# Mixture-of-experts kernel on one core: how the first expert pair's slots are filled, and where the sorted gather stands

## The chip, the cores and the metric

The kernel runs on one core of a Trainium2 chip. The metric is the device time of one execution in microseconds, the median of three runs. One further execution was taken by the hardware profiler; every row shown comes from that one. PE is TensorE (matmuls), DVE is VectorE, ACT is ScalarE, POOL is GpSimd, and SP is SyncE, whose queue issues the weight transfers.

## The reference

A trunk of two layers over 256 tokens of width 1024, all in float32. Each layer has a mixer (attention) with a residual and then a mixture of experts with a residual. The change lies in the second:

```python
def hier_moe(xn, w_rg, b_rg, w_re, b_re, w_gate, w_up, w_down):
    ...
    g_sel = jnp.argmax(g_logits, axis=-1)              # one of 4 groups
    ...
    top_w, top_i = lax.top_k(p_e, EXPERT_TOPK)         # 2 of the group's 8 experts
    ...
    y = jnp.zeros_like(xt)
    for e in range(N_EXPERTS):                         # 32
        h = jax.nn.silu(xt @ w_gate[e]) * (xt @ w_up[e])
        y = y + combine[:, e:e + 1] * (h @ w_down[e])
```

Each token counts for two of 32 experts; for the others `combine` is zero. All experts' weights (32 x 3 x 1024 x 512 floats, 201 MB a layer) have to be read.

## The kernel before

**Tokens.** The 256 tokens are two tiles of 128 (`t` = 0, 1). `xn[:, t]` holds a tile with tokens on partitions; `xT` holds the same turned, for the router.

**Expert pairs.** The experts are worked off in 16 pairs. A pair has 128 slots, 64 for each of its two experts (`SLOTS`). `xg` holds a pair's token columns, already turned: 8 blocks `k` of 128 rows of the width by the slots. A pair is 12 weight chunks of 1 MB: 4 gate chunks (bank 2 of PSUM), 4 up chunks (bank 3), 4 down chunks. In a chunk, each `k` has one product for each of the two experts, side by side in the array's columns (L1671).

**Weights.** Chunks are loaded into 16 places in SBUF and a few spare ones. A place is loaded again when PE has used what lay there (`s_used`), and SP issues these loads in a fixed order: the chunks that follow pair 0's loads wait first for pair 0's gate chunks 0 to 3 one by one, then for its up chunks one by one (L494, 1 MB each), and then for its second and fourth down chunk, from where on two chunks are one transfer (L501, 2 MB). Pair 0's own weights are loaded during the mixer.

**Routing and sorting.** PE computes the router's logits for a tile (`route`), DVE finds group and experts (`route` on DVE, `chose`), PE forms running counts with a triangular matrix (`ranks`: L1624, L1625 for the rank among all picks, L1628 for the counts by expert), and DVE makes of the rank a one-hot matrix `pick[:, t]` of 128 tokens by 256 places (`picks`, L1151 to L1157). PE multiplies each of the 8 blocks of `xn[:, t]` with it (`gather`, L1640, two blocks to a bank of PSUM): the result is the tile's picks sorted by expert, up to 256 of them. Copies with the norm's gain (ACT's `gathered_copy` L806 for tile 0, DVE's L1200 for tile 1) bring them to SBUF as `sorted_x[0]` and `sorted_x[1]`.

**Filling the slots.** For each expert ACT copies a range of columns of `sorted_x[0]` and behind it a range of `sorted_x[1]` into `xg`; where the ranges start is read from tables of counts (`ranges`, L826). For pair 0, `first_ranges` does it block by block: L831 for the first expert's tile 0 of all blocks, then for each `k` L837, L840, L842, where tile 1 is read straight from PSUM. PE's gate product for `k` waits for these three (L1669). POOL makes the weighted one-hot matrices `pickw` for the way back (`pick_rows`, L633), which PE turns (L1744).

**The order on PE around the change**, written out by hand: the last part of the mixer's output, `ranks(l, 0)`, the second half of tile 1's router, `gather(l, 0)` for all four banks, `ranks(l, 1)`, three products that only keep PE at work (`KEPT_AT_WORK`, L1830), banks 0 and 1 of `gather(l, 1)`, then pair 0's gate block with banks 2 and 3 of `gather(l, 1)` after its first two chunks, the up block, and after a wait for DVE's product of SiLU(gate) and up (`hid`, L1277) the turning of `hid` (L1735) and the down chunks (L1680). DVE's order: routing of tile 1, `picks(l, 1)`, `ranks(l)` (which ends with the routing weights), four copies L1200, L1277.

Of the kernel before, what the change touches and what calls it, by code (L numbers as in the profile page):

```python
# [21 lines left out]
ALU = mybir.AluOpType  # L22
# [3 lines left out]
P = 128  # L26
# [159 lines left out]
KEPT_AT_WORK = 3  # L186
# [6 lines left out]
GATHER_BANK = ((0, 1, 2, 3), (6, 7, 4, 5))  # L193
# [3 lines left out]
FIRST_COPIES = 1 + NK * (COPIES - 1)  # L197
# [19 lines left out]
def build(nc, x, x_and_rows, gain0, t5, ln_mix, ln_ffn, ln_final, ab_in, ab_out, lam, subln, c_in, c_out, rel,  # L217
          w_rg, b_rg, w_re, b_re, w_gate, w_up, w_down, consts, hot_t5, hot_rel, out):
    ctx = ExitStack()
    with ctx:  # L220
# [69 lines left out]
        known = at(3072, NT, 2 * EXPERTS + 1)  # L290
        pickw = at(3584, NT, AT_ONCE * SLOTS)
# [271 lines left out]
        def _(pool):  # L563
# [34 lines left out]
            for l in range(DEPTH):  # L598
# [19 lines left out]

                def pick_rows(i, first=False):

                    experts = bass.ds(i % PAIRS * AT_ONCE, AT_ONCE)
                    if not first:
                        pool.wait_ge(s_pw[l], i * PICKS)
# [39 lines left out]
        def _(act):  # L663
# [109 lines left out]
            for l in range(DEPTH):  # L773
# [6 lines left out]
                def counts_copy(t):  # L780

                    act.wait_ge(s_rk, 2 * NT * l + 2 * t + 2)
                    act.activation(known[:, t], PS[:, 5, t * P:t * P + 2 * EXPERTS + 1], ACT.Copy).then_inc(s_known, 1)
# [17 lines left out]
                def gathered_copy(b):  # L801

                    act.wait_ge(s_g, NK * l + b + 1)
# [23 lines left out]

                def first_ranges(to0, first1, to1, second1):

                    act.wait_ge(s_xa, NK // PER_BANK * (l + 1))  # L830
                    act.activation(xg[:, :, 0:SLOTS], sorted_x[0].rearrange("p (b n) -> p b n", b=NK)[:, :, 0:SLOTS], ACT.Copy)\  # L831
                        .then_inc(s_xg[l], 1)
                    for k in range(NK):
                        bank, o = PS[:, GATHER_BANK[1][k // PER_BANK]], k % PER_BANK * SEQ
                        act.wait_ge(s_g, NK * l + NK // PER_BANK + k // PER_BANK + 1)
                        act.wait_ge(s_xg[l], 3 * k + 1)
                        act.activation(mix[:, bass.ds(to0 + k * AREA, SLOTS)], bank[:, o:o + SLOTS], ACT.Copy, scale=ffn_gain(l, k))\  # L837
                            .then_inc(s_xg[l], 1)
                        act.wait_ge(s_xg[l], 3 * k + 2)
                        act.activation(xg[:, k, SLOTS:2 * SLOTS], acts[:, bass.ds(first1 + (NT * D + k * SEQ), SLOTS)], ACT.Copy).then_inc(s_xg[l], 1)  # L840
                        act.wait_ge(s_xg[l], 3 * k + 3)
                        act.activation(mix[:, bass.ds(to1 + (k * AREA + SLOTS), SLOTS)], bank[:, bass.ds(second1 + o, SLOTS)], ACT.Copy,  # L842
# [1062 lines left out]
```

## Time and profile before

| what | value |
|---|---|
| time, median of 3 runs | 1183.36 us (1182.89 to 1183.46) |
| time of the profiled execution | 1183.12 us |
| its span, first to last instruction | 1181.3 us |
| mean granted clock of TensorE | 0.996 |
| busy share: PE, ACT, DVE, POOL | 95%, 21%, 20%, 14% |
| moved by DMA | 443.33 MB, mean 375 GB/s |
| pair 0's first gate product, layer 0 and 1 | 154.09 and 738.71 us |

How to read it: the span is divided into two layers of about 590 us, each a mixer and then the 16 pairs. A matmul in float32 runs as two instructions. PE's busy share says little, since the durations of matmuls overlap: what counts is from start to start. In a timeline row, the number in brackets is the idle time of the engine just before, and who ended it.

### The profile page before, as it was taken

The numbers are of one execution on the slowest core, as the hardware profiler recorded it, in microseconds if no ns is written. First come the engines' busy times: TensorE is split into PE (matmuls) and PEld (weight loads), VectorE is DVE, ScalarE is ACT, GpSimd is POOL, SyncE is SP. The second block draws the span as 40 slices with busy tenths as digits, with TensorE's granted clock in tenths as the row PEclk, the third lists the DMA queues.
The fourth block names the chain that finished last, engine by engine and source line by source line (L and its number), as shares of the span: only waits on it lengthen the run. The fifth ranks groups of instructions, "written<-read, shape, count | busy, mean of one in ns | idle before, by whom it ended". The sixth has DMA issues, their size and how long they took to land.

```text
span 1181.3 us, 14644 instructions
## 1 busy us (share of the span) xinstructions
PE 1117.4 (95%) x5246; PEld 507.1 (43%) x5246; DVE 237.0 (20%) x637; ACT 243.4 (21%) x568; POOL 168.5 (14%) x347
## 2 busy tenths in 40 slices
PE   8999999999999888889999999999999998888897
PEld 6876543333333332323398856333333333333332
DVE  2864331000000000000145544300000000000002
ACT  2144251111211111111112233411211111111112
POOL 0003011111111111110046510211111111111100
PEclk9999999999999999999999999999999999999999
DMA  7985589999999999999998355899999999999994
GB/s 260 348 333 225 203 318 428 429 426 428 428 426 431 428 428 428 428 427 428 423 353 353 113 209 208 340 429 427 427 427 428 429 427 428 428 429 428 427 429 199
DMA packets 48590, 443.33 MB, mean 375 GB/s; under 512 B 9564, under 2 KB 14744, under 8 KB 16792
## 3 DMA queue, kind: packets, MB, share of 16 engines
q1 hardware_dynamic: 47464, 441.34, 90.0%
q10 hardware_dynamic: 1072, 1.26, 0.3%
q8 instruction: 35, 0.57, 0.2%
q14 instruction: 19, 0.16, 0.0%
HBM read 441.49 MB, written 1.09 MB: 375 GB/s over the span
## 4 chain that ended last, share of the span: by engine, by line
PE 67%; DMA 28%; ACT 2%; DVE 1%; issue 1%; ACTq 0%; SPq 0%; POOL 0%; DVEq 0%; POOLq 0%
PE PS L1671 24%; PE PS L1680 13%; DMA places<-in_moe_w_up 12%; DMA places<-in_moe_w_gate 11%; PE PS L1687 7%; PE PS L1555 5%; PE PS L1361 5%; PE PS L1423 4%; DMA places<-in_moe_w_down 3%; PE PS L1427 2%; PE PS L1435 1%; PE PS L1510 1%; DMA bias<-in_c_rel_bias 1%; PE PS L1539 1%; PE PS L1384 1%
## 5 line engine op out<-in xcount | busy, mean ns | idle before, releaser
L1671 PE MATMUL PS<-places,mix 128*64 128x512 f32 x1984 | 444.2, 597 | 46.2 <-DMA places<-in_moe_w_up 31.3
L1671 PEld LDWEIGHTS PS<-places,mix 128*64 128x64 f32 x1984 | 141.1, 137 | 340.6 <-issue 278.3
L1680 PE MATMUL PS<-places,gain_att 128*64 128x512 f32 x960 | 213.8, 596 | 0.8 <-ACT gain_att L861 0.5
L1687 PE MATMUL PS<-mix 128*128 128x512 f32 x256 | 124.8, 608 | 0.0
L826 ACT ACTIVATE mix<-acts 128x512 f32 x120 | 76.3, 636 | 229.7 <-PE PS L1671 217.3
L1680 PEld LDWEIGHTS PS<-places,gain_att 128*64 128x64 f32 x960 | 65.8, 137 | 124.5 <-issue 122.8
L574 POOL TENSOR_TENSOR sm<-sm 128x1 f32<-128x1 f32 x32 | 6.2, 193 | 692.9 <-PE PS L1762 660.3
L1279 DVE TENSOR_TENSOR mix<-PS,mix 128x512 f32<-128x512 f32 x28 | 19.4, 692 | 420.2 <-PE PS L1671 420.2
L633 POOL TENSOR_SCALAR mix<-drop 128x64 f32<-128x64 f32 x128 | 72.2, 584 | 0.0
L1687 PEld LDWEIGHTS PS<-mix 128*128 128x128 f32 x256 | 43.2, 189 | 60.0 <-issue 60.0
L873 ACT ACTIVATE mix<-PS 128x512 f32<-128x512 f32 x32 | 19.1, 598 | 236.8 <-PE PS L1680 224.9
L853 ACT ACTIVATE mix<-PS 128x512 f32<-128x512 f32 x32 | 19.1, 597 | 209.2 <-PE PS L1671 209.2
L1285 DVE COPY mix<-PS 128x512 f32<-128x512 f32 x32 | 22.1, 691 | 195.4 <-PE PS L1680 185.1
L1423 PE MATMUL PS<-acts,places 128*128 128x256 f32 x224 | 52.3, 386 | 0.0
L1423 PEld LDWEIGHTS PS<-acts,places 128*128 128x128 f32 x224 | 41.4, 190 | 8.3 <-issue 2.9
L1555 PE MATMUL PS<-places,mix 128*128 128x512 f32 x96 | 43.8, 598 | 0.0
L1361 PE MATMUL PS<-acts,places 128*128 128x128 f32 x336 | 40.5, 277 | 0.0
L1361 PEld LDWEIGHTS PS<-acts,places 128*128 128x128 f32 x336 | 38.8, 192 | 0.9 <-issue 0.7
L681 ACT ACTIVATE gain_att<-gain_att,sm 128x128 f32<-128x128 f32 (+1 forms) x64 | 28.5, 447 | 37.8 <-DVE sm L991 37.8
L1281 DVE COPY mix<-PS 128x256 f32<-128x256 f32 x32 | 13.6, 425 | 110.5 <-PE PS L1762 98.1
L690 ACT ACTIVATE gain_att<-PS 128x256 f32<-128x256 f32 (+2 forms) x32 | 14.4, 450 | 61.4 <-PE PS L1510 61.2
L1555 PEld LDWEIGHTS PS<-places,mix 128*128 128x128 f32 x96 | 17.3, 190 | 17.9 <-issue 17.9
(245 smaller groups left out, 801.0 us busy)
## 6 DMA issues: line engine op xcount, KB each, us to landing
places<-in_moe_w_gate SPq DMA_DIRECT2D x56, 2048.0 KB, 25.1
places<-in_moe_w_down SPq DMA_DIRECT2D x54, 2048.0 KB, 32.5
places<-in_moe_w_up SPq DMA_DIRECT2D x52, 2048.0 KB, 30.4
places<-in_moe_w_gate SPq DMA_DIRECT2D x16, 1024.0 KB, 10.9
places<-in_moe_w_up SPq DMA_DIRECT2D x16, 1024.0 KB, 6.5
places<-in_moe_w_down SPq DMA_DIRECT2D x16, 1024.0 KB, 7.4
places<-in_c_w_in SPq DMA_DIRECT2D x12, 1024.0 KB, 20.7
places<-in_ab_w_in SPq DMA_DIRECT2D x8, 1024.0 KB, 14.1
```

The source lines that it names most:

```text
L633: pool.tensor_scalar(pickw[:, t, e * SLOTS:(e + 1) * SLOTS], now_slots, now[:, t, e:e + 1], now_w[:, t, e:e + 1], ALU.is_equal, ALU.mult). ...
L681: act.activation(att[:, u % ATT, j, 0:n], att[:, u % ATT, j, 0:n], ACT.Exp, bias=nmax[:, u % ATT, j:j + 1], accum_out=den[:, 2 * u + j:2 * ...
L826: act.activation(dst[:, blocks, 0:SLOTS], src[:, blocks, 0:SLOTS], ACT.Copy).then_inc(s_xg[l], 1)
L1279: dve.tensor_tensor(hid, PS[:, 3], hid, ALU.mult).then_inc(s_hi[l], 1)
L1285: dve.tensor_copy(ye[:, 512:1024], PS[:, 7]).then_inc(s_yd[l], 1)
L1361: last = mm(PS[:, bank, m * P:(m + 1) * P], held, moved, start=(k == 0), stop=(k == 3))
L1423: last = mm(bank[0:m, half * SEQ:(half + 1) * SEQ], w[:, k, half * P:half * P + m], src[:, k, :], start=(k == 0), stop=(k == NK - 1))
L1427: last = mm(bank[:, half * CW:(half + 1) * CW], src[:, k, half * P:half * P + P], w[:, k, :], start=(k == 0), stop=(k == NK - 1))
L1555: last = mm(PS[:, OUT_BANK[q]], src[:, t * P:(t + 1) * P], wo[:, k // KPC, k % KPC, 512 * b:512 * b + 512], start=(m == 0), stop=(m == NK ...
L1671: last = mm(PS[e * SLOTS:(e + 1) * SLOTS, 2 + part, :], xg[:, k, e * SLOTS:(e + 1) * SLOTS], w[e][:, kk, :], start=(k == 0), stop=(k == NK ...
L1680: last = mm(PS[e * SLOTS:(e + 1) * SLOTS, 6 + b, :], hidT[:, k, e * SLOTS:(e + 1) * SLOTS], w[e][:, 512 * b:512 * b + 512], start=(k == 0) ...
L1687: last = mm(PS[:, Y_BANK[q]], pickT[:, t], ye[:, 512 * b:512 * b + 512], start=first, stop=final)
```

## The change

For pair 0 the slots are no longer filled by ranges of the sorted columns. For the pair's two experts a product of its own gives each token's slot number (`slot_numbers`: the triangular matrix with the pair's two columns of `chose_before`, for tile 1 the count of tile 0 added), from which a one-hot matrix `slot_hot[:, t]` of 128 tokens by 128 slots is made, on POOL for tile 0 and on DVE for tile 1. PE multiplies all 8 blocks of both tiles with it and adds up both tiles in PSUM banks 0 and 1 (`first_rows`), and DVE copies each bank with the gain into `xg` (`first_rows` on DVE). `first_ranges` on ACT goes, and so do the three products that keep PE at work.

The sorted gather is still needed for pairs 1 to 15. Banks 0 and 1 of tile 0 stay where they were. Banks 2 and 3 of tile 0 now stand between pair 0's gate and up block, and bank `b` of tile 1 behind up chunk `b`, the last one behind the last up chunk. On DVE, `slot_numbers(l, 1)` and the two copies stand ahead of `picks(l, 1)`; the four copies L1200 still stand ahead of L1277. POOL's first `pick_rows` waits until the new products are done, because `pickw` and `slot_hot` share their place.

```diff
-KEPT_AT_WORK = 3
...
-GATHER_BANK = ((0, 1, 2, 3), (6, 7, 4, 5))
+GATHER_BANK = ((6, 3, 7, 6), (4, 5, 7, 6))
+GATHERS = 10
+FREED_BY = {(0, 3): 1, (1, 2): 3, (1, 3): 4}
...
-FIRST_COPIES = 1 + NK * (COPIES - 1)
+FIRST_COPIES = 2
...
+                pool.wait_ge(s_pk, 4 * l + 1)
+                for e in range(AT_ONCE):
+                    ins = pool.tensor_scalar(slot_hot[:, 0, e * SLOTS:(e + 1) * SLOTS], kon[:, 3 * P:3 * P + SLOTS], slot_no[:, 0, e:e + 1], None,
+                                             ALU.is_equal)
+                ins.then_inc(s_base, 1)
+
                 def pick_rows(i, first=False):
...
-                    if not first:
+                    if first:
+                        pool.wait_ge(s_g, GATHERS * l + 4)
+                    else:
                         pool.wait_ge(s_pw[l], i * PICKS)
...
-                act.wait_ge(s_base, 3 * l + 2)
-                to0, first1 = entry_of(0, 0, 1), entry_of(0, 1, 0)
-                for b in range(NK // PER_BANK):
+                for b in range(2):
                     gathered_copy(b)
                 exps_of(1)
-                to1 = entry_of(0, 1, 1)
                 counts_copy(1)
-                act.wait_ge(s_base, 3 * l + 3)
-                second1 = act.value_load(tables[0:1, 2, 1:2], min_val=0, max_val=P)
-                first_ranges(to0, first1, to1, second1)
+                for b in range(2, NK // PER_BANK):
+                    gathered_copy(b)
+                act.wait_ge(s_base, 4 * l + 4)
                 act.activation(sm[:, 126:127], half[:, 0:1], ACT.Silu)
...
+            def slot_numbers(l, t):
+
+                dve.wait_ge(s_rk, 3 * (NT * l + t) + 1)
+                ins = dve.scalar_tensor_tensor(slot_no[:, t], PS[:, 2, t * P:t * P + AT_ONCE], 1.0, chose[:, t, 0:AT_ONCE], ALU.add, ALU.mult)
+                if t == 0:
+                    ins.then_inc(s_pk, 1)
+                    return
+                link(ins)
+                for e in range(AT_ONCE):
+                    ins = dve.tensor_scalar(slot_hot[:, t, e * SLOTS:(e + 1) * SLOTS], kon[:, 3 * P:3 * P + SLOTS], slot_no[:, t, e:e + 1], None,
+                                            ALU.is_equal)
+                ins.then_inc(s_pk, 1)
+
+            def first_rows(l):
+
+                for b in range(2):
+                    ks = (DEPTH + l) * NK + 4 * b
+                    dve.wait_ge(s_g, GATHERS * l + b + 3)
+                    dve.tensor_tensor(xg[:, 4 * b:4 * b + 4, 0:AT_ONCE * SLOTS], PS[:, b].rearrange("p (k n) -> p k n", k=4),
+                                      gain_col[:, ks:ks + 4].unsqueeze(2).broadcast_to((P, 4, AT_ONCE * SLOTS)), ALU.mult).then_inc(s_xg[l], 1)
...
                 residual(l, 3)
+                slot_numbers(l, 0)
                 picks(l, 0)
                 route(l, 1)
+                slot_numbers(l, 1)
+                first_rows(l)
                 picks(l, 1)
...
+                last = mm(PS[:, 2, o:o + AT_ONCE], before, chose_before[:, t, 0:AT_ONCE], start=True, stop=(t == 0))
+                if t:
+                    last = mm(PS[:, 2, o:o + AT_ONCE], ones, chose_before[:, 0, 0:AT_ONCE], start=False, stop=True)
+                last.then_inc(s_rk, 1)
...
+                    if (t, b) in FREED_BY:
+                        pe.wait_ge(s_xa, NK // PER_BANK * l + FREED_BY[t, b])
...
+            def first_rows(l, t):
+
+                if t == 0:
+                    pe.wait_ge(s_base, 4 * l + 1)
+                else:
+                    pe.wait_ge(s_pk, 4 * l + 3)
+                pe.wait_ge(s_xn, NT * l + t + 1)
+                for k in range(NK):
+                    last = mm(PS[:, k // 4, k % 4 * P:(k % 4 + 1) * P], xn[:, t, k * P:(k + 1) * P], slot_hot[:, t],
+                              start=(t == 0 and k % 4 == 0), stop=(t == 1 and k % 4 == 3))
+                    if t and k % 4 == 3:
+                        last.then_inc(s_g, 1)
...
-                    if first and c == 0:
-
-                        pe.wait_ge(s_xa, NK // PER_BANK * (l + 1))
-                    if first and 0 < c < NK // PER_BANK - 1:
-                        gather(l, 1, [c + 1])
+                    if first and c == UP_CHUNKS:
+                        pe.wait_ge(s_xa, NK // PER_BANK * l + 2)
+                        gather(l, 0, [2, 3])
...
-                            pe.wait_ge(s_xg[l], 3 * k + 4)
+                            pe.wait_ge(s_xg[l], k // 4 + 1)
...
                     for c in range(2 * UP_CHUNKS):
                         up_chunk(0, True, 0, 0, c)
+                        if c >= UP_CHUNKS:
+                            gather(l, 1, [c - UP_CHUNKS])
...
-                gather(l, 0)
+                gather(l, 0, [0, 1])
+                first_rows(l, 0)
                 ranks(l, 1)
-                for _ in range(KEPT_AT_WORK):
-                    mm(PS[:, GATHER_BANK[1][0], 0:SEQ], ones, pick[:, 0], start=True, stop=True)
-                gather(l, 1, range(2))
+                first_rows(l, 1)
                 experts(l)
```

## Rows read from the trace of the kernel before

**Rows 1.** The page: shares of the chain that ended last, by engine.

```profile
PE 67%; DMA 28%; ACT 2%; DVE 1%; issue 1%; ACTq 0%; SPq 0%; POOL 0%; DVEq 0%; POOLq 0%
```

**Rows 2.** That chain, end of layer 0: start us, us, what.

```profile
380.88 31.93 DMA places<-in_moe_w_gate
...
544.69 36.06 DMA places<-in_moe_w_down
...
580.89 3.65 PE PS L1722 x16
```

**Rows 3.** Busy time by stretch; the last columns: clock, DMA share, GB/s.

```profile
152.40:156.40 4.00, 3.22 (x15) 1.08 (x13) 3.20 (x16) 2.41 (x9) 0.85 (x5) 1.00 0.06 25
156.47:179.70 23.23, 22.38 (x100) 7.65 (x102) 6.75 (x29) 9.80 (x25) 5.45 (x15) 1.00 0.95 360
180.00:380.00 200.00, 200.00 (x880) 71.13 (x878) 14.66 (x26) 33.74 (x56) 23.70 (x64) 1.00 1.01 428
...
741.09:764.40 23.31, 22.47 (x100) 7.66 (x102) 6.89 (x27) 9.84 (x25) 5.42 (x15) 1.00 0.96 360
```

**Rows 4.** Timeline of SyncE's issues, both layers: start us, us, what.

```profile
156.47 8.37 SPq L494 DMA_DIRECT2D places<-in_moe_w_up  x4
177.00 3.76 SPq L501 DMA_DIRECT2D places<-in_moe_w_gate  x2
...
741.09 8.39 SPq L494 DMA_DIRECT2D places<-in_moe_w_up  x4
...
761.63 3.76 SPq L501 DMA_DIRECT2D places<-in_moe_w_gate  x2
```

**Rows 5.** Timeline of PE, pair 0 of layer 0.

```profile
154.09 1.08 PE L1671 MATMUL PS<-places,mix 128*64 128x512 f32 x4 [0.60 <-ACT mix L842]
...
156.36 1.13 PE L1640 MATMUL PS<-mix,acts 128*128 128x256 f32 x4
157.42 1.94 PE L1671 MATMUL PS<-places,mix 128*64 128x512 f32 x8
159.28 1.13 PE L1640 MATMUL PS<-mix,acts 128*128 128x256 f32 x4
...
163.39 7.95 PE L1671 MATMUL PS<-places,mix 128*64 128x512 f32 x36 [0.17 <-ACT mix L842]
```

**Rows 6.** Timeline, tile 0's gather in both layers, DVE in layer 1.

```profile
144.37 5.14 PE L1640 MATMUL PS<-mix,acts 128*128 128x256 f32 x16
...
730.04 3.72 PE L1640 MATMUL PS<-mix,acts 128*128 128x256 f32 x16
730.26 0.26 DVE L1104 SCALAR_TENSOR_TENSOR mix<-PS,sm,br_gain 128x36 f32<-128x36 f32 x1 [0.27 <-PE PS L1616]
...
734.54 0.19 DVE L1151 SCALAR_TENSOR_TENSOR mix<-PS,mix 128x32 f32<-128x32 f32 x1 [0.47 <-PE PS L1625]
```

**Rows 7.** Timeline of DVE, layer 0: pick of tile 1, copy, product.

```profile
149.91 0.19 DVE L1151 SCALAR_TENSOR_TENSOR mix<-PS,mix 128x32 f32<-128x32 f32 x1 [1.43 <-PE PS L1625]
...
150.56 0.35 DVE L1156 TENSOR_SCALAR mix<-acts,mix 128x256 f32<-128x256 f32 x1
...
155.40 0.69 DVE L1200 TENSOR_TENSOR acts<-PS,br_gain 128x512 f32<-128x512 f32 x1
...
171.39 0.76 DVE L1277 TENSOR_TENSOR mix<-PS,mix 128x256 f32<-128x256 f32 x2 [7.25 <-PE PS L1671]
```

**Rows 8.** The chain in the mixer of layer 1, products of 128 columns.

```profile
608.65 5.37 PE PS L1361 x48
```

**Rows 9.** Busy time by stretch, columns as in rows 3: clock, first transfers.

```profile
144.00:146.00 2.00, 2.00 (x7) 1.73 (x7) 1.30 (x7) 0.85 (x1) 0.31 (x1) 0.50 1.01 422
...
156.00:157.00 1.00, 1.00 (x5) 0.59 (x4) 0.09 (x1) 0.67 (x3) 0.97 (x3) 1.00 0.00 0
157.00:159.00 2.00, 2.00 (x11) 0.57 (x9) 0.69 (x1) 1.26 (x5) 1.93 (x6) 1.00 0.80 172
```

**Rows 10.** DMA issue at 156.47: KB, us to landing.

```profile
places<-in_moe_w_up SPq DMA_DIRECT2D x1, 1024.0 KB, 6.2
```

More of the change, by code:

```diff
@@ L290, in build @@
         known = at(3072, NT, 2 * EXPERTS + 1)
+        slot_no, slot_hot = at(5072, NT, AT_ONCE), at(3584, NT, AT_ONCE * SLOTS)
         pickw = at(3584, NT, AT_ONCE * SLOTS)
@@ L780, in counts_copy @@
                 def counts_copy(t):
-                    act.wait_ge(s_rk, 2 * NT * l + 2 * t + 2)
+                    act.wait_ge(s_rk, 3 * (NT * l + t) + 3)
                     act.activation(known[:, t], PS[:, 5, t * P:t * P + 2 * EXPERTS + 1], ACT.Copy).then_inc(s_known, 1)
@@ L801, in gathered_copy @@
                 def gathered_copy(b):
-                    act.wait_ge(s_g, NK * l + b + 1)
+                    act.wait_ge(s_g, GATHERS * l + (1, 2, 5, 6)[b])
                     for kk in range(PER_BANK):
@@ L826, in ranges @@
                             act.activation(dst[:, blocks, 0:SLOTS], src[:, blocks, 0:SLOTS], ACT.Copy).then_inc(s_xg[l], 1)
[L828 to L842, printed above, removed]
-                                       scale=ffn_gain(l, k)).then_inc(s_xg[l], 1)
                 def experts(i, first=False, final=False):
@@ L1148, in picks @@
             def picks(l, t):
-                dve.wait_ge(s_rk, 2 * NT * l + 2 * t + 1)
+                dve.wait_ge(s_rk, 3 * (NT * l + t) + 2)
                 link(dve.scalar_tensor_tensor(prod[:, t], PS[:, 4, t * P:t * P + EXPERTS], 1.0, chose[:, t], ALU.add, ALU.mult,
@@ L1195, in gathered_copy @@
             def gathered_copy(l, b):
-                dve.wait_ge(s_g, NK * l + NK // PER_BANK + b + 1)
-                dve.wait_ge(s_xg[l], 3 * PER_BANK * (b + 1) + 1)
+                dve.wait_ge(s_g, GATHERS * l + 7 + b)
                 ks = (DEPTH + l) * NK + b * PER_BANK
@@ L1630, in gather @@
             def gather(l, t, banks=range(NK // PER_BANK)):
-                pe.wait_ge(s_pk, NT * l + t + 1)
+                pe.wait_ge(s_pk, 4 * l + 2 * t + 2)
                 pe.wait_ge(s_xn, NT * l + t + 1)
```

## The prediction

> **What bounds the kernel now.** I read four views in this order. The chain of work that ended last comes first [rows 1, 2]: PE holds 67% of it, but late in each layer its longest pieces are weight transfers, 36 us at a time, after which PE has a few microseconds of work. The reader is to see that the expert stage ends when the last weights land, not when PE has done its products. The windows of DMA rate come next [rows 3]: from 180 to 380 us the DMA moves 428 GB/s, as fast as it moves at any time, so a chunk of 1 MB (1,049 KB of 10^3 bytes) takes 2.45 us. No later time is left in which a late byte could be made up. What the change is worth is therefore the time by which this saturated stream comes sooner or later, once in each layer.
>
> The same view shows where the stream is not saturated. From 152.40 to 156.40 it moves 25 GB/s: all places in SBUF are full and no chunk has been used. From 156.47 to 179.70 it moves 360 GB/s, 8,363 KB, which is the eight chunks that pair 0's gate and up chunks make room for. At 428 GB/s they would take 19.6 us; 23.2 were spent. Layer 1 has the same window, 741.09 to 764.40.
>
> Third, SyncE's issues [rows 4]. The first chunk's release lets the stream start at 156.47 and 741.09; the next transfers after those eight, of 2 MB each, wait until pair 0's second down chunk is used, and go out at 177.00 and 761.63. By bytes the eight chunks are through at 179.70 and 764.40, so these issues come only 2.7 us before the stream would run dry. The whole forecast turns on these two instants: the first issue and the 177.00 issue. Fourth, the timeline of PE and DVE between them [rows 5 to 9].
>
> **The front of the stage: it comes sooner.** Tile 0 costs nothing on the path. Its slot product is one small matmul, two instructions of about 0.11 us (the nearest row: 48 instructions of 128 columns in 5.37 us [rows 8]), and delays DVE's pick of tile 0 by some 0.2 us; DVE's next work, the routing of tile 1, waits 0.27 us for PE in layer 1 anyway [rows 6] and longer in layer 0. GpSimd's two compares lie behind gathers of tile 0 on PE. PE's own load before the ranks of tile 1 is unchanged: two banks of 256 columns go, eight products of 128 columns come, and 16 x 0.112 us equals 8 x 0.22 us (3.72 us for 16 [rows 6]). Without that cover tile 0's part would cost about 1.8 us a layer.
>
> Tile 1: DVE now reads its rank at 149.91 [rows 7], after four PE instructions. The slot number is read after four as well, at the same 149.91, and takes 0.19 us and a link of 0.04. The two 64-wide compares are not in the trace; a 256-wide one takes 0.35 us [rows 7]. Two cost between 0.3 (both overlapped) and 0.7; I take 0.45. PE starts the eight products at 150.65. The first four are through after 8 x 0.112 us and a drain of 0.28, at 151.8, and DVE copies them in 0.69 us (the 128x512 copy with a gain [rows 7]): the gate block starts at 152.55, against 154.09 now [rows 5], 1.55 us sooner. In layer 1 the same steps from 734.54 [rows 6] give 737.15. Dropping the three filler products costs nothing here, since the new products stand in their place.
>
> The first chunk is used 1.94 us after its start (eight instructions [rows 5]), at 154.5 instead of 156.47. So the stream starts 2.0 us sooner. ScalarE's range copies go entirely; they were what PE waited for in the gate block.
>
> **The back of the stage: it comes later.** The gate block now runs through: four chunks of eight instructions at 1.72 us each (36 in 7.95 us with the drain [rows 5]), 6.87 us, ending at 159.4. Behind it come six banks of gather that used to lie ahead of the up block. Their price stands in the trace, switches between the two weight widths included: from the start of a bank at 156.36 to the next at 159.28, one bank and one chunk, are 2.92 us; 1.06 from a bank's start to the chunk's [rows 5]. The first two banks (tile 0) cost 0.14 + 0.86 + 1.06 = 2.06 us: the first up chunk starts at 161.5. The last one ends after 3 x 2.92 + 1.72 us, at 171.95. In the kernel before, 36 instructions from 163.39 put it at 171.1.
>
> Then comes the term that decides. A bank follows the last up chunk too: it starts at 172.1 and lasts 1.13 us [rows 5], and DVE must copy it (0.69 us) before it reaches, in its own order, the product of gate and up. That product starts at 171.39 now, right after the last chunk [rows 7]; it would start at 173.95, 2.55 us later. Behind it are queued the turning of the hidden rows, ScalarE's copy and all down chunks. So the issue of 177.00 moves to 179.55, and 761.63 to 764.15.
>
> The other added waits are covered. DVE holds pick, rank and weights of tile 1 behind the two copies, some 3.4 us; their first reader is a gather at about 163. GpSimd's first slot picks now wait for the products' end, and PE turns them only in the down block. ScalarE's last two gathered copies end some 3 us after the gate block, and its table load and SiLU follow before the up block ends.
>
> **The sum for the stream.** Started at 154.5, eight chunks could be through at 176 (19.6 us and a start-up); the last of them is released at 172.15, so 176 to 178. The next issue comes at 179.55: the stream stops, and must start again. What a start costs: from the issue at 156.47 to 159.00 it moved 344 KB [rows 9], 0.80 us' worth in 2.53 us, so 1.73 us are lost. Bounds: at least 0.5 us, in which not a byte moves [rows 9]; at most these 1.73 and another 1.9, which the thin queue lost between 159 and 179.70 (23.2 - 19.6 - 1.73). I take 1.73, the nearest row. Layer 0: 179.55 + 1.73 - 179.70 = +1.58 us; layer 1: 764.15 + 1.73 - 764.40 = +1.48. Together +3.1 us on the profiled execution's own 1183.12: 1186.2. The median of the runs is 0.24 above that execution, less than this sum can resolve; I predict 1186.1.
>
> A lone 1 MB transfer took 6.2 us from issue to landing [rows 10]. The Trainium skill (DMA: Bandwidth & Descriptors, section on the anatomy of one DMA) gives a fixed 2.0 us and bytes over 436 GB/s, an estimate of 4.4 us for it; the row is longer. By the page's 2.0 us in place of 1.73 the sum would be +3.6 us instead of +3.1, so both call it a loss.
>
> **The rivals.**
> - *The stream never runs dry (faster).* If the last bank's gather and copy slip in beside the last up chunk, or the sooner start leaves enough chunks in flight, only the front counts: 2.0 us in each layer, 1179.1. For it: the new gate block has no waits for ScalarE. Against it: PE and DVE both take these in written order. It decides if the 2 MB issue comes no later than about 177.
> - *The restart is hidden anyway (same).* A 2 MB transfer has twice the packets to spread, and with the lower bound of 0.5 us a layer loses 0.3: 1183.8.
> - *The clock falls (slower still).* In layer 0 the granted clock was 0.50 from 144 to 146 us, the 1.2 GHz level, after a stretch of small products [rows 9], and 16 gather instructions took 5.14 us there against 3.72 in layer 1 [rows 6]. With the filler gone and DVE's steps between products, a second such stretch would add 1.4 us in a layer: 1187.6, or 1189.0 for both. Against it: the new products leave PE idle for only some 0.3 us. The Trainium skill (TensorE: Matmul & The Clock Gate, section on HAM oscillation) says that idle gaps throttle PE to half its clock, which speaks against taking fillers away; layer 0's row agrees.
>
> **How the numbers follow.** Chances: the forecast 0.48, never dry 0.15, hidden 0.25, clock 0.12. A measurement of this kernel can tell 0.2%, 2.4 us, from no change: "same" reaches from 1181.0 to 1185.7. Of the forecast's own range, 1183.8 to 1188.5 (lower restart bound; half of the upper bound's extra), some 0.12 lies inside it. So same is 0.25 + 0.12 = 0.37, slower 0.36 + 0.12 = 0.48, faster 0.15. The range of 1181.5 to 1188.5 leaves out most of the first rival below and half of the clock's above, together about 2 in 10.
>
> **What would show it.** After: the gate block starts about 152.5 and runs without gaps; SyncE's first issue at 154.5; DVE's gate-up product at 174, behind a copy of a gathered bank; the 2 MB issue at 179.5 with a stretch of low DMA rate just ahead of it, in both layers. Wrong it would be if that stretch is missing, if the copy does not stand in front of the product, or if the clock row is below 1.00 between 148 and 153.

## The result, and the profile after

The changed kernel took 1187.6 us (median of 6 runs, 1186.82 to 1188.78) against 1183.12 (6 runs): ratio 1.0039, 95% interval 1.0028 to 1.0049. Timed again on another chip it took 1186.45 us (12 runs) against 1182.85: 1.0030 [1.0019, 1.0040]. It is slower, and both medians lie in the range. The execution profiled after took 1188.06 us, span 1186.2, against 1183.12 and 1181.3.

The page's chain of work by engine answers to [rows 1]: still PE and the weights, late in both layers.

```profile
PE 68%; DMA 29%; DVE 2%; issue 1%; ACT 0%; POOL 0%; SPq 0%; DVEq 0%; POOLq 0%
```

PE in pair 0 of layer 0 answers to [rows 5]; L1670 is the new slot product, L1701 an expert chunk, L1659 the gather, L1767 the turning of `hid`.

```profile
151.95 2.05 PE L1670 MATMUL PS<-mix,acts 128*128 128x128 f32 x16
153.99 7.09 PE L1701 MATMUL PS<-places,mix 128*64 128x512 f32 x32
161.00 1.99 PE L1659 MATMUL PS<-mix,acts 128*128 128x256 f32 x8
162.93 1.94 PE L1701 MATMUL PS<-places,mix 128*64 128x512 f32 x8
164.79 1.13 PE L1659 MATMUL PS<-mix,acts 128*128 128x256 f32 x4
165.85 1.94 PE L1701 MATMUL PS<-places,mix 128*64 128x512 f32 x8
...
173.58 1.13 PE L1659 MATMUL PS<-mix,acts 128*128 128x256 f32 x4
175.82 0.77 PE L1767 MATMUL PS<-acts,mix 128*128 128x128 f32 x4 [1.12 <-DVE mix L1290]
```

The gate block runs without a gap, the up chunks start 2.92 us apart, and the last bank stands between the last chunk and the turning. DVE in the same stretch, answering to [rows 7]:

```profile
151.28 0.16 DVE L1152 SCALAR_TENSOR_TENSOR mix<-PS,mix 128x2 f32<-128x2 f32 x1 [2.04 <-PE PS L1639]
151.48 0.42 DVE L1158 TENSOR_SCALAR mix<-acts,mix 128x64 f32<-128x64 f32 x2
153.15 0.69 DVE L1167 TENSOR_TENSOR mix<-PS,br_gain 128x512 f32<-128x512 f32 x1 [1.25 <-PE PS L1670]
...
174.75 0.69 DVE L1210 TENSOR_TENSOR acts<-PS,br_gain 128x512 f32<-128x512 f32 x1 [2.24 <-PE PS L1659]
175.35 0.74 DVE L1290 TENSOR_TENSOR mix<-PS,mix 128x256 f32<-128x256 f32 x2
```

The copy at 174.75 stands in front of the product, which comes at 175.35. SyncE's issues, layer 0 and then layer 1, answer to [rows 4]:

```profile
155.95 5.48 SPq L496 DMA_DIRECT2D places<-in_moe_w_up  x4
164.90 9.11 SPq L496 DMA_DIRECT2D places<-in_moe_w_down  x4
180.95 3.76 SPq L503 DMA_DIRECT2D places<-in_moe_w_gate  x2
```

```profile
743.22 5.48 SPq L496 DMA_DIRECT2D places<-in_moe_w_up  x4
752.17 9.11 SPq L496 DMA_DIRECT2D places<-in_moe_w_down  x4
768.22 3.76 SPq L503 DMA_DIRECT2D places<-in_moe_w_gate  x2
```

And the windows around the 2 MB issue; the last column is GB/s, as in [rows 3].

```profile
175.00:177.00 2.00, 1.03 (x6) 0.59 (x8) 1.10 (x3) 0.70 (x3) 0.00 (x0) 1.00 1.01 393
177.00:179.00 2.00, 2.00 (x12) 0.52 (x8) 0.00 (x0) 1.73 (x4) 0.00 (x0) 1.00 0.66 262
179.00:181.00 2.00, 2.00 (x11) 0.74 (x12) 1.68 (x10) 0.71 (x2) 1.80 (x4) 1.00 0.09 29
181.00:183.00 2.00, 2.00 (x12) 0.69 (x10) 1.69 (x11) 0.00 (x0) 1.14 (x5) 1.00 0.75 139
183.00:185.00 2.00, 2.00 (x12) 0.61 (x10) 1.61 (x8) 0.60 (x1) 0.00 (x0) 1.00 0.85 360
```

The stream is all but empty at 179 (29 GB/s) and starts anew behind the issue at 180.95. From 177 to 185 it moved 1,580 KB where 428 GB/s would move 3,424: 4.3 us are lost in this one hole. Ahead of the issue 2.6 us of it are lost (1,130 KB short from 177 to 181), behind it 1.7 (714 KB from 181 to 185). Layer 1 has the same hole: 311, 41, 123 and 295 GB/s in the four windows from 764 to 772, 4.4 us lost. PE is shown busy from 177 on, so its busy share does not show the hole.

**One mark for each layer.** Executions start differently (below), so times are best counted from the last residual of the mixer on DVE (L1077 before, L1067 after; the mark), ahead of all that was changed: 140.81 and 726.65 us before, 141.84 and 729.10 after. A layer's length is here from its mark to the next one, or to the end of the span.

| from the mark, us | gate block | first issue | 2 MB issue | length | lowest clock at the routing |
|---|---|---|---|---|---|
| before, layer 0 | 13.28 | 15.66 | 36.19 | 585.84 | 0.50 |
| before, layer 1 | 12.06 | 14.44 | 34.98 | 454.65 | 1.00 |
| after, layer 0 | 12.15 | 14.11 | 39.11 | 587.26 | 0.50 |
| after, layer 1 | 12.15 | 14.12 | 39.12 | 457.10 | 0.50 |

The 4.9 us between the two spans are 1.03 ahead of the first mark, 1.42 in layer 0 and 2.45 in layer 1. Two of these were not as forecast, the first and the third, and in the third the clock differs: after, it fell in layer 1 too.

### The profile page after: what moved, and what is told of

Same layout as the page of the kernel before. It is cut to its first block, busy times and chain, and to the rows that moved or that the text cites. A ratio compares the mean times of both kernels' runs of the same rounds, so it can differ in the third digit from the quotient of the medians.

```text
span 1186.2 us, 14652 instructions
## 1 busy us (share of the span) xinstructions
PE 1126.6 (95%) x5310; PEld 517.0 (44%) x5310; DVE 240.7 (20%) x649; ACT 228.2 (19%) x518; POOL 169.9 (14%) x351
## 4 chain that ended last, share of the span: by engine, by line
PE 68%; DMA 29%; DVE 2%; issue 1%; ACT 0%; POOL 0%; SPq 0%; DVEq 0%; POOLq 0%
PE PS L1701 23%; DMA places<-in_moe_w_up 12%; PE PS L1710 12%; DMA places<-in_moe_w_gate 11%; DMA places<-in_moe_w_down 6%; PE PS L1717 6%; PE PS L1436 5%; PE PS L1568 5%; PE PS L1374 5%; PE PS L1440 2%; PE PS L1659 2%; PE PS L1448 1%; PE PS L1523 1%; PE PS L1552 1%; PE PS L1421 1%; PE PS L1397 1%
## 5 line engine op out<-in xcount | busy, mean ns | idle before, releaser
L1701 PE MATMUL PS<-places,mix 128*64 128x512 f32 x1984 | 442.2, 595 | 42.1 <-DMA places<-in_moe_w_up 29.8
L1701 PEld LDWEIGHTS PS<-places,mix 128*64 128x64 f32 x1984 | 141.8, 137 | 331.6 <-issue 275.4
L836 ACT ACTIVATE mix<-acts 128x512 f32 x120 | 76.3, 636 | 225.5 <-PE PS L1701 213.1
```

Of the source, the lines that this page charges most:

```text
L836: act.activation(dst[:, blocks, 0:SLOTS], src[:, blocks, 0:SLOTS], ACT.Copy).then_inc(s_xg[l], 1)
L1701: last = mm(PS[e * SLOTS:(e + 1) * SLOTS, 2 + part, :], xg[:, k, e * SLOTS:(e + 1) * SLOTS], w[e][:, kk, :], start=(k == 0), stop=(k == NK ...
```

## The experiments

Edits are against the changed kernel unless said otherwise.

**The front alone.** Banks 2 and 3 of tile 0 and all four of tile 1 are left out, with their copies.

```diff
-GATHERS = 10
+GATHERS = 4
...
-                for b in range(2, NK // PER_BANK):
-                    gathered_copy(b)
...
-                for b in range(NK // PER_BANK):
-                    gathered_copy(l, b)
...
-                        gather(l, 0, [2, 3])
...
-                        if c >= UP_CHUNKS:
-                            gather(l, 1, [c - UP_CHUNKS])
```

> The changed kernel without the six late banks of the gather and their copies (banks 2 and 3 of tile 0, all of tile 1); pairs 1 to 15 then work on columns that were not gathered, which takes the same time. Theory (the front is a gain, the back eats it): the stream never runs dry, up and down chunks follow without gaps, the 2 MB issue comes near 173, before the eight chunks are through, and the time is 2.0 to 3.4 us a layer below the kernel before: 1176 to 1179. Rival (the first issue is worth nothing because the stream was late for other reasons): 1183 or more.

1177.08 us, ratio 0.9960 [0.9946, 0.9974], as expected. The 2 MB issue comes 31.66 and 30.15 us after the mark, and the stream has no hole; windows of layer 0:

```profile
171.00:173.00 2.00, 2.00 (x10) 0.58 (x9) 1.74 (x10) 0.64 (x1) 1.97 (x5) 1.00 0.98 414
173.00:175.00 2.00, 2.00 (x12) 0.72 (x10) 1.71 (x11) 0.00 (x0) 0.97 (x4) 1.00 1.04 434
175.00:177.00 2.00, 2.00 (x12) 0.71 (x10) 1.53 (x7) 0.60 (x1) 0.00 (x0) 1.00 1.02 406
```

Beside the layers of before with the same clock, layer 0 is 2.9 us shorter and layer 1 4.2. This is not the front's worth alone: of the 4.5 and 4.8 us by which the 2 MB issue comes sooner, the sooner start of the gate block is 1.2 and 1.5, and the rest is work that is no longer done. It shows that the six banks turn the change into a loss; that it is their place, and not only their work, is shown by the block behind the up block, below.

**The back alone, on the kernel before.**

```diff
...
                         up_chunk(0, True, 0, 0, c)
+                    pe.wait_ge(s_xd, NK // PER_BANK * (l + 1))
+                    for kk in range(PER_BANK):
+                        last = mm(PS[:, GATHER_BANK[1][3], kk * SEQ:(kk + 1) * SEQ], sorted_x[0][:, kk * P:(kk + 1) * P], pick[:, 1], start=True, stop=True)
+                    last.then_inc(s_again, 1)
...
+                dve.wait_ge(s_again, l + 1)
+                dve.tensor_tensor(at(2560, PER_BANK, SEQ), PS[:, GATHER_BANK[1][3]].rearrange("p (k n) -> p k n", k=PER_BANK),
+                                  gain_col[:, 0:PER_BANK].unsqueeze(2).broadcast_to((P, PER_BANK, SEQ)), ALU.mult)
```

> The kernel before, in which the front stays as it is and only the back is made later: behind the last chunk of pair 0's up block TensorE does tile 1's last bank of sorted tokens a second time (four products), and VectorE copies it once more ahead of the product of gate and up. The result is not used. Theory (what comes later at the back is paid in time once the stream has run dry): the product moves from 171.4 to about 173.3 and the 2 MB issue from 177.0 to about 179.0, and since the stream already runs low there, each layer loses about 1 us: 1185.0, ratio 1.0017. Rival (the stream of transfers hides a late back, and what the change costs comes from elsewhere): the issue moves as far, the time stays at 1183, within 0.5 us. Rival (the late product is paid in full): +2 us a layer, 1187.

1185.48 us, ratio 1.0022 [1.0013, 1.0031]. The product came at 173.20 and the issue at 178.80:

```profile
178.80 3.76 SPq L502 DMA_DIRECT2D places<-in_moe_w_gate  x2
...
764.11 3.76 SPq L502 DMA_DIRECT2D places<-in_moe_w_gate  x2
```

Counted from the marks both issues are late by 1.7 us and the layers longer by 0.78 and 0.96 us, each beside the layer of before with the same clock. Neither rival holds: a late back is not hidden, and here it costs some half of its lateness, as expected.

**The last bank behind the turning of `hid`.** It gets a PSUM bank of its own, and DVE's copy of it stands behind the product.

```diff
-GATHER_BANK = ((6, 3, 7, 6), (4, 5, 7, 6))
+GATHER_BANK = ((6, 3, 7, 6), (4, 5, 7, 1))
...
-                for b in range(NK // PER_BANK):
+                for b in range(NK // PER_BANK - 1):
                     gathered_copy(l, b)
...
-                        if c >= UP_CHUNKS:
+                        if UP_CHUNKS <= c < 2 * UP_CHUNKS - 1:
                             gather(l, 1, [c - UP_CHUNKS])
...
+                    gather(l, 1, [NK // PER_BANK - 1])
...
```

> The changed kernel with one bank moved: tile 1's last bank goes to PSUM bank 1 and is gathered behind the turning of hid, and DVE copies it behind the product of gate and up instead of ahead of it; ScalarE waits for that copy before its ranges for pair 1. Theory (the product is held up by one bank and one copy): DVE's product starts right behind the last up chunk, about 1.7 us sooner (173.7 instead of 175.35 in layer 0), the 2 MB issue at about 179.4 instead of 180.95, and the time falls by about 3 us, to 1184.5. Rival (the loss comes from the half clock ahead of the gate block): the time stays within 1 us of the changed kernel, 1187.

1184.55 us, ratio 1.0016 [1.0007, 1.0025]. The turning now follows the last chunk after 0.53 us, and the bank comes behind it:

```profile
171.67 1.94 PE L1704 MATMUL PS<-places,mix 128*64 128x512 f32 x8
174.14 0.77 PE L1770 MATMUL PS<-acts,mix 128*128 128x128 f32 x4 [0.53 <-DVE mix L1291]
174.75 1.03 PE L1662 MATMUL PS<-mix,acts 128*128 128x256 f32 x4
```

The product comes 1.64 us sooner, as expected, but the 2 MB issue only 0.98 instead of some 1.55, because the moved bank now stands between the two. Layer 0 is 0.9 to 1.1 us shorter (586.14, against the two lengths with a fall of the clock in the last table), and layer 1 about 1.0 (454.87, without a fall). So about 1 us a layer hung on the bank and copy ahead of the product, as the prediction said, but not all of the loss. The expected fall of 3 us came out in the medians because the changed kernel's first median stood high; the layers show 2.

**Tile 1's banks among the down chunks.** One follows the last up chunk, one stands ahead of the third down chunk and two ahead of the fourth; all copies behind the product.

```diff
...
-                        if c >= UP_CHUNKS:
-                            gather(l, 1, [c - UP_CHUNKS])
+                    gather(l, 1, [0])
...
                         if k % 2 == 0:
                             pe.wait_ge(s_hT[l], 1 + k // 2)
+                        if k >= 2:
+                            gather(l, 1, ([1], [2, 3])[k - 2])
                         down_chunk(0, 0, k)
```

> The changed kernel with tile 1's four banks taken out of the up block: one between the last up chunk and the turning of hid, one ahead of down chunk 2, two ahead of down chunk 3; DVE copies them behind the product of gate and up. Banks 2 and 3 of tile 0 stay ahead of the up block. Theory: the 2 MB issue moves from 180.95 to about 176, before the stream runs dry, but the next one (fourth down chunk) moves from 184.4 to 183 only and pair 1 starts 3 us late; the stream loses 1 to 2 us there and gains 3.3: 1181 to 1183. Rival (any place costs the same, PE's work is what counts): 1187.

1186.01 us, ratio 1.0037 [1.0023, 1.0051]: a miss. The 2 MB issue did come sooner, 34.0 us after the mark against 39.1, and the second one of its pair 40.8 against 42.5. But the banks' copies are late for pair 1, whose slots wait for ACT's ranges (L836):

```profile
183.60 11.81 PE L1704 MATMUL PS<-places,mix 128*64 128x512 f32 x54 [2.01 <-ACT mix L836]
```

Pair 1 starts 30.7 us behind the gate, against 30.2 in the changed kernel and 26.1 before, and the releases that hang on it follow (46.4 us after the mark, against 46.0 and 43.1). At the same clock the layers are only 0.4 to 0.6 us shorter than the changed kernel's (586.63 and 456.70, both with a fall). A sooner release is worth little when the ones behind it are not sooner.

**Fillers back in.** Three products of 256 columns, as the change had dropped, between the ranks of tile 0 and the second half of tile 1's router.

```diff
                 ranks(l, 0)
+                for _ in range(3):
+                    mm(PS[:, 1, 0:SEQ], ones, kon[:, 3 * P:3 * P + SEQ], start=True, stop=True)
                 route(l, 1, range(NK // 2, NK))
```

> The changed kernel with three filler products of 256 columns between tile 0's ranks and the second half of tile 1's router. Rival of the clock: the granted clock stays at 1.00 through the gather in both layers, the gather and the first products before tile 1's ranks take 3.7 us instead of 5.2, and the time falls by 1 to 2 us although the fillers themselves cost 0.9 us a layer. Theory without the clock: the fillers only cost, 1187.6 plus 1 to 2 us. If the clock still falls, the fillers stand in the wrong place, and only the clock row is an answer.

1186.8 us, ratio 1.0035 [1.0021, 1.0049]. The clock stayed at 1.00 in both layers, and the gate block started 11.48 and 11.59 us after the marks: 0.6 sooner than with a fall (12.15), 0.9 later than without one (10.66, below). The fillers cost about what they save: the clock did as the rival said, the time did not. That the fillers kept the clock is likely and not shown by this profile alone, since one of three profiles of the changed kernel has no fall either. The mean clocks of the timed runs speak for it: 0.998 or more in all five with fillers, in four of 18 without.

**All six banks in one block ahead of the up block.**

```diff
-GATHER_BANK = ((6, 3, 7, 6), (4, 5, 7, 6))
+GATHER_BANK = ((6, 3, 7, 6), (4, 5, 0, 1))
...
                         gather(l, 0, [2, 3])
+                        gather(l, 1)
...
-                        if c >= UP_CHUNKS:
-                            gather(l, 1, [c - UP_CHUNKS])
```

> The changed kernel with the same six late banks in one block between pair 0's gate and up blocks, so that no bank stands between the up block's chunks and none between the last chunk and the product. In the changed kernel the four up chunks with a bank behind each take 2.92 us each, 1.94 + 1.13 less overlap; back to back a chunk takes 1.77 and a bank about 0.98, so the block as a whole is shorter by about 0.6 to 1.4 us. Theory (the back's lateness sets the loss): gate to 2 MB issue falls from 26.96 us to about 25.6 to 26.3, near that of the kernel with the last bank behind the turning of hid (25.97), and the time with it to about 1184.5 to 1186, between that kernel (1184.6) and the changed one. Rival (the switches between banks and chunks cost nothing of their own; only the front counts): the time of the changed kernel, 1187.5. Rival (the wait for the first up chunk's issue counts): the banks delay the first down issue, which stood at 164.90, by 4 us, and the time goes to 1190.

1184.25 us, ratio 1.0010 [1.0000, 1.0020], a little better than expected. Six banks in a row take 5.38 us until the up block starts; in the changed kernel a bank takes 1.06 us until the next chunk starts:

```profile
151.37 7.08 PE L1702 MATMUL PS<-places,mix 128*64 128x512 f32 x31
158.38 5.45 PE L1659 MATMUL PS<-mix,acts 128*128 128x256 f32 x24
163.76 7.09 PE L1702 MATMUL PS<-places,mix 128*64 128x512 f32 x32
171.38 0.77 PE L1766 MATMUL PS<-acts,mix 128*128 128x128 f32 x4 [0.53 <-DVE mix L1290]
```

The 2 MB issue follows the gate's start by 25.13 us, 1.83 sooner than in the changed kernel. With the last bank behind the turning it was 25.97 us, with the same six banks ahead of that issue. Up to the product, five banks among the chunks took 19.71 us there and six in a row 19.53 here; since a bank in a row costs 0.86 (below), the three changes to a bank and back that are gone had cost 1.04 us. Behind the product the last bank cost only 0.66 there (6.26 us to the issue against 5.60), which leaves the 0.84 us between the two.

**All six banks in one block behind the up block.** ACT's copies stand behind its SiLU of the gate, DVE's behind the product.

```diff
...
-                        gather(l, 0, [2, 3])
...
-                        if c >= UP_CHUNKS:
-                            gather(l, 1, [c - UP_CHUNKS])
+                    gather(l, 0, [2, 3])
+                    gather(l, 1)
...
```

> The changed kernel with all six late banks in one block behind the last chunk of pair 0's up block, ahead of the turning of hid; the product of gate and up and its wait then stand beside the banks, and the copies out of PSUM follow the product. Theory: the product comes about 168.9 where the gate starts at 154.0 (14.9 behind the gate, 21.4 in the changed kernel), the first down issue about 2 us sooner, the turning waits for the banks until about 174.3, pair 1 starts about 28.4 behind the gate (30.2 in the changed kernel, 29.2 with the last bank behind the turning, 26.1 before): 1182.5 to 1184. Rival (the product's time decides, not when the down block and pair 1 come): 1179 or less. Rival (the six copies are late for pair 1's ranges, as in the kernel with banks among the down chunks): pair 1 starts 30 or more behind the gate, 1186.

1181.02 us (12 runs), ratio 0.9984 [0.9972, 0.9995]: lower than the time before by 2 us, 0.16%, and lower than the theory's 1182.5 to 1184, with pair 1 at 27.5 us behind the gate instead of 28.4. At the same clock its layers are 584.63 us (with a fall) and 453.06 (without): 1.2 and 1.6 shorter than before, 2.4 to 2.9 shorter than the changed kernel's. PE, and SyncE's issues:

```profile
153.06 13.95 PE L1704 MATMUL PS<-places,mix 128*64 128x512 f32 x64
166.94 5.45 PE L1663 MATMUL PS<-mix,acts 128*128 128x256 f32 x24
172.23 0.60 PE L1770 MATMUL PS<-acts,mix 128*128 128x128 f32 x4
```

```profile
155.03 5.48 SPq L496 DMA_DIRECT2D places<-in_moe_w_up  x4
161.90 5.48 SPq L496 DMA_DIRECT2D places<-in_moe_w_down  x4
177.30 3.76 SPq L503 DMA_DIRECT2D places<-in_moe_w_gate  x2
```

All eight chunks are released by 167 us, one each 1.7 us. The banks are not hidden: DVE's product starts at 167.05, and without them PE waits 0.52 us for it (in the kernel of the front alone), not 5.3. The 2 MB issue follows the gate by 24.24 us, against 19.60 without the banks and 26.96 in the changed kernel. But what they hold up now is this issue and what follows, none of the eight chunks ahead of it. The hole is still there, but small:

```profile
177.00:179.00 2.00, 2.00 (x12) 0.72 (x10) 1.73 (x11) 0.00 (x0) 1.49 (x5) 1.00 0.78 184
179.00:181.00 2.00, 2.00 (x12) 0.63 (x10) 1.55 (x10) 0.26 (x1) 0.00 (x0) 1.00 0.79 319
```

(488 + 218) KB are missing at 428 GB/s, 1.65 us, where the changed kernel lost 4.3.

**Three behind the up block, three ahead of the third down chunk.**

```diff
...
-                        gather(l, 0, [2, 3])
...
-                        if c >= UP_CHUNKS:
-                            gather(l, 1, [c - UP_CHUNKS])
+                    gather(l, 0, [2, 3])
+                    gather(l, 1, [0])
...
+                        if k == 2:
+                            gather(l, 1, [1, 2, 3])
                         down_chunk(0, 0, k)
```

> The changed kernel with three of the six late banks in one block behind the last chunk of pair 0's up block and three ahead of the third down chunk. Theory: the 2 MB issue comes about 22.5 behind the gate (20.5 before, 27.0 in the changed kernel), pair 1 starts about 28.4 behind it if the copies come in time: 1182 to 1183.5. Rival (what is moved behind the 2 MB issue is paid at the next issue, as in the kernel with banks among the down chunks): the stream runs low twice, 1185 to 1186.5.

1182.58 us, ratio 0.9996 [0.9984, 1.0007]. The time is as expected, no better than with all six behind the up block: in layer 0 the first 2 MB issue is 2.6 us sooner, but the second of its pair has to wait for the banks, 6.70 us from issue to issue's end instead of 3.76.

**Both kernels again, unchanged.**

> The kernel before, unchanged, profiled a second time, to see which of its marks vary between executions. Theory (the last residual of layer 0 at 140.8 or 141.8 and a clock that falls to 0.50 or does not in the routing are of the execution, not of the kernel): the gate block starts 13.3 us behind the last residual in a layer whose clock falls and 12.1 in one whose clock does not. Rival (they are of the kernel): the last residual at 140.8, the clock falls in layer 0 alone, 1183.1.

> The changed kernel, unchanged, profiled a second time. Theory (as beside): in a layer whose clock falls the gate block starts 12.15 us behind the last residual, in one whose clock does not about 10.6, and a layer without a fall is shorter by 1.0 to 1.5 us than the same layer with one (layer 0 587.3, layer 1 457.1 with a fall). Rival (of the kernel): the last residual at 141.8 and a fall in both layers again, 1188.0.

> The changed kernel, unchanged, timed in more rounds. Its layers, compared with layers of the kernel before in which the clock did the same, are longer by 1.2 to 1.4 us (layer 0, with a fall) and 1.2 us (layer 1, without one), 2.4 to 2.6 in all; the six runs of the first comparison stood 4.5 us above. Theory (those six runs held more executions with two falls of the clock, or with a late start, than before had): over more rounds the difference comes down to about 2.5 to 3.5, 1186. Rival (something else in the changed kernel costs 1.5 to 2 us that the two layers' marks miss): it stays at 4.5, 1187.6.

One execution of each gave 1182.51 us (before) and 1185.87 (changed); the 12 timed runs of the changed kernel stand with the result. From the marks of the three profiles, us:

| | mark | gate block | 2 MB issue | length | lowest clock |
|---|---|---|---|---|---|
| before again, layer 0 | 141.72 | 12.10 | 35.01 | 583.92 | 1.00 |
| before again, layer 1 | 725.64 | 13.38 | 36.30 | 455.06 | 0.50 |
| after again, layer 0 | 141.23 | 12.14 | 39.11 | 587.01 | 0.50 |
| after again, layer 1 | 728.24 | 10.66 | 37.62 | 455.86 | 1.00 |
| after timed, layer 0 | 142.59 | 10.55 | 37.52 | 585.36 | 1.00 |
| after timed, layer 1 | 727.95 | 10.66 | 37.63 | 455.95 | 1.00 |

The fall of the clock is of the execution. These windows show it moving to the other layer in the kernel before (the column ahead of the DMA share is the clock; 1.00 is the 2.4 GHz level, 0.50 the 1.2 GHz one), and then the same stage of the two layers of the changed kernel's second profile, from 0.8 us after the mark, with and without it:

```profile
144.00:146.00 2.00, 1.86 (x12) 1.77 (x13) 1.59 (x6) 1.35 (x3) 1.23 (x3) 1.00 1.02 426
...
729.00:731.00 2.00, 2.00 (x7) 1.61 (x7) 1.50 (x8) 0.86 (x2) 0.14 (x1) 0.60 1.01 426
731.00:733.00 2.00, 2.00 (x7) 1.61 (x6) 1.76 (x12) 1.13 (x4) 0.00 (x0) 0.54 1.00 418
```

```profile
142.00:144.00 2.00, 1.83 (x16) 1.70 (x16) 0.79 (x6) 1.74 (x4) 0.72 (x2) 1.00 0.95 348
144.00:146.00 2.00, 1.88 (x11) 1.63 (x11) 1.73 (x8) 1.15 (x1) 1.50 (x5) 0.84 1.04 438
146.00:148.00 2.00, 2.00 (x7) 1.56 (x6) 1.72 (x11) 0.84 (x2) 0.00 (x0) 0.50 0.98 414
```

```profile
729.00:731.00 2.00, 1.83 (x16) 1.70 (x16) 0.79 (x6) 1.74 (x4) 0.72 (x2) 1.00 0.96 352
731.00:733.00 2.00, 1.89 (x12) 1.67 (x12) 1.65 (x7) 1.15 (x1) 1.50 (x5) 1.00 1.01 426
733.00:735.00 2.00, 2.00 (x16) 1.90 (x16) 1.72 (x11) 1.68 (x4) 0.00 (x0) 1.00 0.99 418
```

PE did the same in both layers up to the fall, 1.83 and then 1.88 or 1.89 of 2.00 us busy, and the clock fell in one and not in the other.

Compared layer by layer at the same clock, the change costs in layer 0 1.2 to 1.4 us with a fall (587.26 and 587.01 against 585.84) and 1.44 without (585.36 against 583.92); in layer 1 1.2 to 1.3 without (455.86 and 455.95 against 454.65) and 2.04 with one (457.10 against 455.06). Together that is 2.4 to 3.5 us.

## Why the prediction was right

**The stream runs dry: right.** Both holes stand where they were forecast, and their size too: dry at about 177 (176 to 178), the issue and a restart of 1.73 us behind it were 4.3 us in the working, and 4.3 were lost. Behind the issue 1.7 us were lost, as priced. The layers are 1.2 to 2.0 us longer at the same clock, where the working had +1.58 and +1.48. That this fits so well is in part luck. With the issue as measured, the same sum (issue plus 1.73, less the kernel before's end of the eight chunks) gives +1.95 for layer 0 with a fall and +1.60 for layer 1 without one, where the layers show 1.2 to 1.4 and 1.2 to 1.3. The term that was too high stands against an issue that came later than forecast; where the difference of 0.3 to 0.8 us went is open.

**The back: right.** From the gate's start to the product the working had 21.40 us, the trace 21.36; to the 2 MB issue 27.00 and 26.96. The bank and the copy ahead of the product, 2.92 us from chunk to chunk and the covers for DVE's routing and POOL's picks all stand in the trace (DVE's routing of tile 1 ends at 160.1 us and its first bank starts at 164.79; POOL's picks end at 163.2 and PE turns them at 178.60). Taking the last bank away from that place brought back 1 us a layer; putting such a bank there in the kernel before made it slower by 0.8 and 1.0.

**The front: mis-sized by 0.4 us where the clock falls.** The gate block came 1.13 to 1.23 us sooner with a fall of the clock and 1.40 to 1.55 without, not 1.55 in both layers; the first issue 1.55 to 1.64 with and 1.81 to 1.96 without, not 2.0. In layer 0 of the first profile, counted from the mark, tile 1's products started 0.27 us later than priced (10.11 against 9.84) and the gate block 0.41. The slot number could be read 0.34 us later than the rank before was (9.44 against 9.10 after the mark); the two compares took 0.42, as priced 0.45. The two terms that end in it, the product and the issue, were later by as much: 175.35 is 33.51 after the mark, the working had 33.14.

**The rivals.** Never dry falls by the windows. That the restart is hidden falls too: twice the packets did not shorten it, the windows behind the issue read 139 and 360 GB/s. The clock's fall was half right: it came in layer 1 of the first profile and costs 0.4 to 2 us of a layer's length, but the changed kernel has it in two, one or none of its layers in three profiles, and the kernel before in one of two, in either layer. That layer 0 has the fall and layer 1 not, from which that rival was argued, was an accident of one execution. The Trainium skill (TensorE: Matmul & The Clock Gate, section on HAM oscillation) puts falls of the clock down to idle gaps. This trace agrees on half the clock, 0.50, but not on the gaps: the two stretches above have the same 0.1 to 0.2 us of idle time in 2.00, and only one of them leads to a fall. So "layer 0's row agrees" holds for the half clock alone. Of the three signs that the prediction gave for being wrong one did come, a clock below 1.00 between 148 and 153:

```profile
148.00:150.00 2.00, 2.00 (x13) 1.82 (x12) 1.11 (x7) 1.11 (x5) 0.00 (x0) 0.69 0.98 404
```

It is the fall that layer 0 had before as well, later by the mark's 1.03 us and by some more; it does not account for the loss, since the change costs 1.4 us in layer 0 without any fall too. The fixed 2.0 us that the prediction takes from the Trainium skill (DMA: Bandwidth & Descriptors, section on the anatomy of one DMA) is fitted there for transfers issued through GpSimd; those here go out on SyncE's queue, and the measured 1.7 us decide. The range's upper end, 1188.5, is some 0.4 us above what its own words add up to; both medians lie below either.

**The total.** 1186.1 was forecast; the 12 runs gave 1186.45, the first 6 gave 1187.6. For each run its mean clock is on record: of the 12, the five at 0.996 average 1187.9 us and the seven at 0.997 or more 1185.5, and four of the first six were at 0.996. So the first six probably held more executions with two falls, though the mean clock does not tell them apart for sure: a profile with one fall and one with none both show 0.997. What stays open is about 1 us. The changed kernel is 2.4 to 3.5 us slower by its layers and 3.6 by the 12 runs, and kernels of either front stand so in their medians: back alone 1.7 by its layers and 2.4 by its median, last bank behind the turning 0.5 and 2.1. The start of the execution, below, is the likeliest place for it; that was argued and not shown.

## What to carry to other kernels

Where a saturated stream sets the end, list the releases that let it go on and price a change at each of them: work moved off the first release is paid at a later one if it stands ahead of that one. Here moved work was cheapest in one block behind the last release of a group, where it holds up only what comes behind that group: with the six banks between the chunks the change cost 3.6 to 4.5 us, with them in one block behind the chunks it gained 2. Compare stage by stage from a mark ahead of the change, at the same clock, before an unexplained microsecond is given a cause.

## What the runs showed of the hardware

**The start differs between executions.** The mark of layer 0 lies at 141.84, 141.23 and 142.59 us in three executions of the changed kernel, at 140.81 and 141.72 in two of the kernel before. The chain of work begins in two ways in the same kernel, by the load of the gain column or by that of the tokens, which lands 4 us later (at 9.31 us against 5.14); first the profile after, then the changed kernel again. Which of the two it is does not order the marks (the earlier load goes with the later mark here), so what sets them stays open.

```profile
0.75 4.39 DMA br_gain<-in_gain_column
```

```profile
2.13 7.18 DMA places<-in_x_and_rows
```

**A switch has a price.** Bank and chunk in turn start 2.92 us apart. In a row, from start to start, a bank takes 0.86 us (24 instructions in 5.45 us, of which the last bank lasts 1.13) and a chunk 1.72 (64 in 13.95, of which the last chunk lasts 1.94), together 2.58: each change there and back costs 0.34 us, though the instructions are the same. The kernels with banks in one block agree (1.04 us for three changes, above). What in the change costs this, the other width of the weights or the waits that stand between, was not tested.
